# Reordering the seven half-size products of a fused MLP up-projection so that four of them accumulate in one PSUM bank

**Trace summary.** One profiled execution on the slowest core, in us unless ns is written; L12 is line 12 of the kernel. 1 busy time (PEld: TensorE's weight loads), 2 busy tenths in 40 slices (PEclk: granted clock), 3 DMA queues, 4 the chain that ended last, 5 costly groups with the idle time before them and its releaser, 6 DMA issues.

```text
span 981.8 us, 14885 instructions; the slowest of 8 cores (977.5 to 981.8 us)
## 1 busy us (share of the span) xinstructions
PE 968.1 (99%) x6086; PEld 915.3 (93%) x6086; DVE 622.5 (63%) x862; ACT 458.6 (47%) x728; POOL 105.1 (11%) x97
## 2 busy tenths in 40 slices
PE   8999999999999999999999999999999999999997
PEld 7899999999989999999999999999988899978885
DVE  5676677666867635763477446766543375579886
ACT  5612233334546512571157213753433454579975
POOL 0000000010133012401232014300000010000000
PEclk9999999999999999999999999999999999999999
DMA  8421111242112420242023212232153191287995
GB/s 263 165 66 43 55 54 65 65 162 75 44 47 83 129 87 22 86 130 84 24 86 118 99 44 65 68 127 86 65 180 115 59 301 57 68 294 248 339 319 186
DMA packets 32515, 114.73 MB, mean 117 GB/s; under 512 B 3920, under 2 KB 5072, under 8 KB 32320
## 3 DMA queue, kind: packets, MB, share of 16 engines
q1 hardware_dynamic: 29808, 103.30, 32.1%
q0 software_dynamic: 2496, 10.47, 3.4%
q10 hardware_dynamic: 144, 0.02, 0.0%
HBM read 113.25 MB, written 0.52 MB: 116 GB/s over the span
## 4 chain that ended last, share of the span: by engine, by line
PE 93%; DMA 3%; DVE 2%; ACT 1%; issue 0%; SPq 0%; ACTq 0%; DVEq 0%
PE PS L535 41%; PE PS L704 20%; PE PS L548 18%; PE PS L808 5%; DMA raw<-weights 3%; PE PS L880 2%; PE PS L540 2%; PE PS L870 1%; PE PS L857 1%; PE PS L855 1%; PE PS L590 1%; DMA M<-x_in 1%; DVE more L1339 0%; PE PS L617 0%; PE PS L614 0%; PE PS L603 0%
## 5 line engine op out<-in xcount | busy, mean ns | idle before, releaser
L1006 ACT CAST W_hi<-raw 128x1024 fp32r<-128x1024 f32 x92 | 96.1, 1050 | 152.9 <-PE PS L535 110.1
L535 PE MATMUL PS<-A_hi,W_hi 128*128 128x320 f32 x640 | 146.0, 309 | 0.0
L535 PE MATMUL PS<-A_lo,W_hi 128*128 128x320 f32 x640 | 145.8, 309 | 0.0
L535 PE MATMUL PS<-A_hi,W_lo 128*128 128x320 f32 x640 | 145.7, 309 | 0.0
L1339 DVE TENSOR_TENSOR W_lo<-raw,W_hi 128x1024 fp32r<-128x1024 f32 x92 | 112.1, 1221 | 45.4 <-ACT W_hi L1006 44.2
L535 PEld LDWEIGHTS PS<-A_lo,W_hi 128*128 128x128 f32 x640 | 107.1, 188 | 0.0
L535 PEld LDWEIGHTS PS<-A_hi,W_lo 128*128 128x128 f32 x640 | 107.0, 188 | 0.0
L535 PEld LDWEIGHTS PS<-A_hi,W_hi 128*128 128x128 f32 x640 | 106.9, 188 | 0.0
L991 ACT CAST W_hi<-raw 128x512 fp32r<-128x512 f32 x96 | 56.1, 620 | 80.5 <-PE PS L535 35.5
L1564 DVE TENSOR_TENSOR W_lo<-raw,W_hi 128x512 fp32r<-128x512 f32 x96 | 69.1, 737 | 38.0 <-ACT W_hi L991 38.0
L1669 DVE TENSOR_TENSOR M<-PS,R 128x640 f32<-128x640 f32 x32 | 26.4, 825 | 103.3 <-PE PS L535 103.3
(11 more groups left out here) (282 smaller groups left out, 2073.3 us busy)
## 6 DMA issues: line engine op xcount, KB each, us to landing
raw<-weights SPq DMA_DIRECT2D x140, 512.0 KB, 3.4
X<-weights SPq DMA_DIRECT2D x29, 512.0 KB, 11.3
in_g<-weights SPq DMA_DIRECT2D x18, 512.0 KB, 10.2
M<-bias_in POOLq DMA_DIRECT2D x13, 320.0 KB, 5.1
X<-x_in SPq DMA_DIRECT2D x8, 320.0 KB, 9.2
X<-x_in POOLq DMA_DIRECT2D x8, 320.0 KB, 8.9
M<-x_in SPq DMA_DIRECT2D x8, 192.0 KB, 8.9
M<-rot POOLq DMA_DIRECT2D x1, 1024.0 KB, 6.0
```

Source lines behind the costliest of these rows:

```text
L535: last = pe.matmul(PS[:, pair_of(c) + half, 0:width], w[:, P * k:P * (k + 1)], x[:, k, first + width * half:first + width * (half + 1)], s ...
L1006: act.copy(w_part(u, 0), landed_at(u)).then_inc(w_hi, 1)
```

**Timings so far.**

| what | value |
|---|---|
| time, median of 3 runs | 984.58 us (984.03 to 985.27) |
| profiled execution, its own time | 983.62 us |
| its span on the slowest core | 981.8 us (cores: 977.5 to 981.8) |
| TensorE busy (matmul) | 968.1 us, 99% of the span |
| VectorE busy | 622.5 us, 63% |
| ScalarE busy | 458.6 us, 47% |
| GpSimd busy | 105.1 us, 11% |
| mean granted TensorE clock, by core | 0.994 to 0.999 of full speed |
| products and their blocks, from the first up-projection on | about 271 to 650 us of the span |

**Reference program.**

```python
D_MODEL, SEQ, DEPTH, D_FF = 1024, 1024, 2, 4096

def squared_relu_mlp(h, w1, w2):
    return jnp.square(jax.nn.relu(h @ w1)) @ w2

def reference(x, mix_norm, ffn_norm, w_ffn_in, w_ffn_out, ...):
    for layer in range(DEPTH):
        h = rms_norm(x, mix_norm[layer])
        if layer % 2 == 0:
            x = x + retention_pool_mixer(h, ...)
        else:
            x = x + chunk_attention(h, ...)
        x = x + squared_relu_mlp(rms_norm(x, ffn_norm[layer]), w_ffn_in[layer], w_ffn_out[layer])
    return rms_norm(x, final_norm)
```

**Patch.** Before, a pair's products ran M1, M5, M6, M4 of the pair before, M2, M7, M3; the banks held M1 then M2, M5 then M3, and M6 then M7 then M4. After, the order is M1, M5, M2, M4 of the pair before, M6, M3, M7, and in the last pair of a block M1, M5, M4 of the pair before, M6, M2, M7, M3, M4. M1, M6, M7 and M4 accumulate in one bank, M5 and M3 in another, and M2 has one alone. The weights of M6, M7 and M4 are negated as they are split. Four reads of the banks per pair are ScalarE's (M1, M5, M6 and M4) where there were two (M1, M2), and three are VectorE's (M2, M3, M7) where there were five. The down-projection of a block starts after the reads of all of that block's products (`c12_made`, `q_read`, `c21_made`). The norm's sums and factor are taken at other places of the order, the squares' scratch tile gets a place of its own, and eight semaphores of a reload become two. GpSimd's weight sums (`sum_weights`) are not edited.

```diff
 SUMS = ("M5", "M7", "M6", "M3")
+MINUS = ("M6", "M7", "M4")
...
 def product_order():
 
     order = []
-    for j in range(PAIRS_FB):
-        order += [(j, "M1"), (j, "M5"), (j, "M6")] + [(j - 1, "M4")] * (j > 0) + [(j, "M2"), (j, "M7"), (j, "M3")]
-    return order + [(PAIRS_FB - 1, "M4")]
+    for j in range(PAIRS_FB - 1):
+        order += [(j, "M1"), (j, "M5"), (j, "M2")] + [(j - 1, "M4")] * (j > 0) + [(j, "M6"), (j, "M3"), (j, "M7")]
+    j = PAIRS_FB - 1
+    return order + [(j, "M1"), (j, "M5"), (j - 1, "M4"), (j, "M6"), (j, "M2"), (j, "M7"), (j, "M3"), (j, "M4")]
...
-                pool.dma_start(X[:, k, :], x_in[k, :, PRE:S]).then_inc(x_again[k], 16)
+                pool.dma_start(X[:, k, :], x_in[k, :, PRE:S]).then_inc(x_again[k // 4], 16)
...
-            def product(fb, j, name, bank, start, hi, lo, ready=None):
+            def product(fb, j, name, bank, start, of, ready=None):
 
                 x = PRODUCTS * fb + AT[j, name]
                 pe.wait_ge(up_ready, x + 1)
                 for m in range(PAIRS_FB):
...
-                    for i, (w, b) in enumerate(((0, hi(m)), (0, lo(m)), (1, hi(m)))):
+                    hi, lo = of(m)
+                    for i, (w, b) in enumerate(((0, hi), (0, lo), (1, hi))):
...
-            def up_m4(fb, j):
-
-                pe.wait_ge(c22_made, PAIRS_FB * fb + j + 1)
-                product(fb, j, "M4", 2, False, lambda m: T_hi[:, 2, m, :], lambda m: T_lo[:, 2, m, :], t4_ready)
+            def left(k):
+                return G_hi[:, k, t1], G_lo[:, k, t1]
+
+            def right(k):
+                return G_hi[:, k, t2], G_lo[:, k, t2]
+
+            def summed(i, m):
+                return T_hi[:, i, m, :], T_lo[:, i, m, :]
 
             for fb in range(FB):
-                for j in range(PAIRS_FB):
+                for j, name in ORDER:
                     pair = PAIRS_FB * fb + j
-                    c = C_MLP0 + 2 * KT * fb + 2 * j
-                    if j >= 2:
-                        pe.wait_ge(c11_read, pair - 1)
-                    product(fb, j, "M1", 0, True, lambda m: G_hi[:, 2 * m, t1], lambda m: G_lo[:, 2 * m, t1], first_ready)
-                    if j:
-                        pe.wait_ge(unit_read, c - 2 if j == 1 else c - 3)
-                    product(fb, j, "M5", 1, True, lambda m: G_hi[:, 2 * m, t2], lambda m: G_lo[:, 2 * m, t2], first_ready)
-                    if j >= 2:
-                        pe.wait_ge(unit_read, c - 2)
-                    product(fb, j, "M6", 2, True, lambda m: T_hi[:, 0, m, :], lambda m: T_lo[:, 0, m, :], t2_ready)
-                    if j:
-                        up_m4(fb, j - 1)
-                    pe.wait_ge(q_kept, pair + 1)
-                    product(fb, j, "M2", 0, False, lambda m: G_hi[:, 2 * m + 1, t1], lambda m: G_lo[:, 2 * m + 1, t1],
-                            b2_ready)
-                    pe.wait_ge(u_made, pair + 1)
-                    product(fb, j, "M7", 2, False, lambda m: T_hi[:, 1, m, :], lambda m: T_lo[:, 1, m, :], t3_ready)
-                    pe.wait_ge(v_made, pair + 1)
-                    product(fb, j, "M3", 1, False, lambda m: G_hi[:, 2 * m + 1, t2], lambda m: G_lo[:, 2 * m + 1, t2])
-                    if fb == 0 and j == 0:
+                    c = C_MLP0 + KT * fb
+                    if name == "M1":
+                        if j >= 2:
+                            pe.wait_ge(c21_made, pair - 1)
+                        product(fb, j, name, 0, True, lambda m: left(2 * m), first_ready)
+                    if name == "M5":
+                        if j == 1:
+                            pe.wait_ge(unit_read, c)
+                        if j >= 2:
+                            pe.wait_ge(c12_made, pair - 1)
+                        product(fb, j, name, 2, True, lambda m: right(2 * m), first_ready)
+                    if name == "M2":
+                        if j >= 2:
+                            pe.wait_ge(q_read, pair - 1)
+                        product(fb, j, name, 1, True, lambda m: left(2 * m + 1), b2_ready)
+                    if name == "M6":
+                        pe.wait_ge(q_kept, pair + 1)
+                        product(fb, j, name, 0, False, lambda m: summed(0, m), t2_ready)
+                    if name == "M3":
+                        pe.wait_ge(r_kept, pair + 1)
+                        product(fb, j, name, 2, False, lambda m: right(2 * m + 1))
+                    if name == "M7":
+                        pe.wait_ge(u_kept, pair + 1)
+                        product(fb, j, name, 0, False, lambda m: summed(1, m), t3_ready)
+                    if name == "M4":
+                        pe.wait_ge(c22_made, pair + 1)
+                        product(fb, j, name, 0, False, lambda m: summed(2, m), t4_ready)
+                    if fb == 0 and (j, name) == (0, "M7"):
                         norm_sums(1, WB, bank=0)
-                    if fb == 0 and j == 1:
+                    if fb == 0 and (j, name) == (1, "M7"):
                         norm_spread(1, WB, bank=0)
-                up_m4(fb, PAIRS_FB - 1)
                 if fb == 0:
                     pe.wait_ge(r_ready, 2)
+                pe.wait_ge(c12_made, PAIRS_FB * (fb + 1))
+                pe.wait_ge(q_read, PAIRS_FB * (fb + 1))
+                pe.wait_ge(c21_made, PAIRS_FB * (fb + 1))
                 for n in range(KT):
                     i = 2 * KT * fb + KT + n
-                    col_unit(U_MLP0 + i, C_MLP0 + i, A_hi, A_lo, first=0,
+                    col_unit(U_MLP0 + i, C_MLP0 + KT * fb + n, A_hi, A_lo, first=0,
                              ready=(lambda k, fb=fb: (a_ready, KT * fb + k + 1)) if n == 0 else None)
 
...
-                act.copy(blocks4(product_w(x, 0)), product_raw(fb, j, name)).then_inc(up_hi, 1)
+                act.activation(blocks4(product_w(x, 0)), product_raw(fb, j, name), ACT.Copy,
+                               scale=-1.0 if name in MINUS else 1.0).then_inc(up_hi, 1)
...
-                c_tile = (c1, c2)[n % 2][n // 2 % 2]
-                act.wait_ge(unit_read, C_MLP0 + 2 * KT * fb + n + 1)
-                cols = slice(0, WIN) if n % 2 else slice(HW, WIN)
-                link(act.activation(c_tile[:, cols], c_tile[:, cols], ACT.Relu))
+                pair, c_tile = PAIRS_FB * fb + n // 2, (c1, c2)[n % 2][n // 2 % 2]
+                if n % 2 == 0:
+                    act.wait_ge(q_read, pair + 1)
+                    act.wait_ge(c12_made, pair + 1)
+                    link(act.activation(c_tile, c_tile, ACT.Relu))
+                else:
+                    act.wait_ge(c22_made, pair + 1)
+                    act.wait_ge(c21_made, pair + 1)
+                    link(act.activation(c_tile[:, HW:WIN], c_tile[:, HW:WIN], ACT.Relu, scale=-1.0))
                 link(act.activation(c_tile, c_tile, ACT.Square))
                 act.copy(A_hi[:, n, :], c_tile).then_inc(a_hi, 1)
...
                         split_product(PRODUCTS * fb + i + EARLY)
                     elif i in (PRODUCTS - 4, PRODUCTS - 2):
                         split(U_MLP0 + 2 * KT * fb + KT + (i == PRODUCTS - 2))
+                    if name not in ("M2", "M3", "M7"):
+                        act.wait_ge(up_done, PRODUCTS * fb + i + 1)
                     if name == "M1":
                         if j >= 2:
-                            act.wait_ge(a_ready, KT * fb + 2 * j - 2)
-                        act.wait_ge(up_done, PRODUCTS * fb + i + 1)
-                        act.copy(c2[j % 2][:, 0:HW], up_ps(j, 0)).then_inc(q_kept, 1)
+                            act.wait_ge(a_ready, KT * fb + 2 * j - 3)
+                        act.copy(c1[j % 2][:, 0:HW], up_ps(j, 0)).then_inc(q_kept, 1)
                         if i == 0:
                             split_product(PRODUCTS * fb + EARLY - 1)
                             split_product(PRODUCTS * fb + EARLY)
                         if j:
                             tile_hi(fb, 2 * j - 2)
-                    if name == "M2":
-                        if fb == 0 and j == 0:
-                            act.wait_ge(ss_added, 2 * KT)
-                        act.wait_ge(up_done, PRODUCTS * fb + i + 1)
-                        act.activation(c1[j % 2][:, 0:HW], up_ps(j, 0), ACT.Relu).then_inc(c11_read, 1)
-                        if j:
-                            tile_hi(fb, 2 * j - 1)
-                    if fb == 0 and i == AT[1, "M6"]:
+                    if name == "M5":
+                        if j >= 2:
+                            act.wait_ge(a_ready, KT * fb + 2 * j - 2)
+                        act.copy(c2[j % 2][:, HW:WIN], up_ps(j, 2)).then_inc(r_kept, 1)
+                    if name == "M4":
+                        act.activation(c2[j % 2][:, 0:HW], up_ps(j, 0), ACT.Relu, scale=-1.0).then_inc(c21_made, 1)
+                    if name == "M6":
+                        act.copy(c1[j % 2][:, HW:WIN], up_ps(j, 0)).then_inc(u_kept, 1)
+                    if name == "M3" and j:
```

(53 more changed lines are left out.)

**Forecast.** The prediction took TensorE to bound the stage and summed -1.3 (first block's waits) + 3.2 (copy of the last M4) + 1.1 (norm_spread) = +3.0 us, to 987.6 us, range 985.2 to 990.2.

**After the run.** The kernel needs nearly the same time, 0.5% more.

The changed kernel took 989.32 and 989.69 us in its undisturbed executions, against 984.58 us before: a ratio of 1.005 (95% interval 1.0028 to 1.0071), or some 4.9 us slower. (In its other four executions cores of one die ran at a lower granted clock; they are left out.) The prediction was slower, 987.6 us, within 985.2 to 990.2.

The account below looks back on a forecast made before the run.

Parts of the forecast that it names:

- TensorE bounds the stage, and 2.3 us are all that the change can win: Products into down-projection: matmuls run without a gap; only the first block's two starting waits, 2.0 and 0.3 us, can go.
- The first block keeps about 1 us of waits, a gain of 1.3 us: Start of the first block: two links move from VectorE to ScalarE, M2 ahead of M6; gain 1.3 us.
- The copy of the last M4 costs 0.7 to 0.9 us a block, 3.2 in all: Down-projection start, four blocks: waits for ScalarE's 0.43 us copy plus drain, handoffs and weight load; 3.2 us in all.
- norm_spread waits about 1.1 us: Behind M7 of pair 1, once: 4.6 us of ScalarE and VectorE work against 3.5 us after M6; 1.1 us wait.
- The other products should hide their copies: Remaining products: ScalarE's two more copies per pair cause no wait, some 10.5 us of work in 12.3.
- the copy hides better, 984.9 us, no change: Block ends: M4's copy costs 0.4 us a block, norm_spread's factor is in time; +0.3 us; within 0.2% given 0.28.

**Why the prediction was right, and where its sizes were off.**

**The main cause.** The change made the kernel 4.9 us slower (989.3 to 989.7 against 984.58 us) because TensorE, which has no slack in this stage, was given eight new waits that cost it 8.0 us of issue time, where the old ones that it lost had cost 2.4. (Issue time is what the start of a matmul lies later than the steady 0.147 us after the one before.) The largest part, 3.8 us, is a wait that isn't needed: the first down-projection unit of each of the four blocks waits until ScalarE has copied the last product M4 out of its bank, though that unit writes two other banks. With only this wait moved behind the first unit, the ratio to the kernel before fell from 1.005 to 1.0018. With `norm_spread` (five small matmuls that need the next norm's factor) moved three products later as well it was 0.9981, and with ScalarE's `tile_hi` put ahead of a cast that waits for GpSimd, 0.9965 (0.9951 to 0.9978). So the new order of products with these three moves is a gain of 0.35%, and the three kinds of wait turn it into a loss.

**"TensorE bounds the stage, and 2.3 us are all that the change can win": right but for a side effect.** Before, TensorE waited in the products only at the start of the first block, 2.0 and 0.3 us, 2.74 us of issue time. With the new waits moved away, the kernel gained 0.0035 of the 982.64 us that the kernel before took beside it, 3.4 us. What goes beyond is the clock: behind the 2.0 us wait four of the eight cores of the kernel before ran at half clock for about 3 us (granted 0.50, 1.2 GHz in place of 2.4), which cost them another 1.55 us, and without the waits none did. On cores whose clock stayed full, products and blocks took 369.7 us before and on most cores 367.3 us without the new waits, 2.4 us less; on those with the dip they took 371.2 to 371.7 us before, so these won 3 to 4.

**"The first block keeps about 1 us of waits, a gain of 1.3 us": undersized.** Of the 2.74 us 0.35 are left, a gain of 2.4. In the kernel before, M7 waited 2.0 us of them. Now it needs no difference that VectorE makes late, only a copy by ScalarE, which came in time.

**"The copy of the last M4 costs 0.7 to 0.9 us a block, 3.2 in all": right, slightly small.** It cost 1.03 us of issue time in the first block and 0.91 in each of the others, 3.8 us. The parts are to be read from the timeline of the changed kernel at the end of the second block (start us, us, engine, instruction; core 7):

```profile
431.72 0.83 DVE L1655 TENSOR_TENSOR A_lo<-M,A_hi 128x640 fp32r<-128x640 f32 x1 [0.79 <-ACT A_hi L1161]
431.86 0.30 PE L707 MATMUL PS<-T_hi,W_lo 128*128 128x320 f32 x1
432.20 0.44 ACT L1186 ACTIVATE M<-PS 128x320 f32<-128x320 f32 x1 [0.51 <-PE PS L707]
...
432.84 0.53 PE L537 MATMUL PS<-A_hi,W_hi 128*128 128x320 f32 x2 [0.68 <-DVE A_lo L1655]
```

The last matmul runs out (0.30), ScalarE starts 0.04 later, copies (0.44), and 0.20 later TensorE starts: 0.98 us from start to start in place of 0.147. (The end of a matmul is modelled, so the split of the first 0.34 us is less sure than the sum.) The bracket names VectorE's `tile_lo`, which ended at 432.55, but with the wait for the copy moved away the whole idle was gone, and the next matmul started while that `tile_lo` still ran, which shows that the name was wrong. The same kind of wait added to the kernel before, where VectorE does the read, cost 1.35 us a block and a ratio of 1.0048.

**"norm_spread waits about 1.1 us": the wait was foreseen, its size was less than half.** It idled 2.4 us (2.65 of issue time). The prediction chained copy, cast, `tile_hi`, `tile_lo`, subtraction and reciprocal from the end of M6. The step that failed is the cast: it was taken to follow the copy of M6 at once. ScalarE's list in the changed kernel (start us, us, engine, instruction [idle before, releaser]):

```profile
292.12 0.43 ACT L1188 COPY M<-PS 128x320 f32<-128x320 f32 x1 [0.28 <-PE PS L707]
293.88 0.64 ACT L1008 ACTIVATE W_hi<-raw 128x512 fp32r<-128x512 f32 x1 [1.33 <-PE PS L707]
294.42 0.45 ACT L1159 ACTIVATE M<-M 128x320 f32<-128x320 f32 x1
294.90 0.74 ACT L1160 ACTIVATE M<-M 128x640 f32<-128x640 f32 x1
295.68 0.73 ACT L1161 CAST A_hi<-M 128x640 fp32r<-128x640 f32 x1
```

and VectorE's behind it:

```profile
296.44 0.83 DVE L1655 TENSOR_TENSOR A_lo<-M,A_hi 128x640 fp32r<-128x640 f32 x1 [0.95 <-ACT A_hi L1161]
297.18 0.68 DVE L1594 SCALAR_TENSOR_TENSOR W_lo<-raw,W_hi 128x512 fp32r<-128x512 f32 x1
297.78 0.18 DVE L1688 RECIPROCAL R_tok<-sd_tok 128x5 f32<-128x5 f32 x1
```

Before the cast at 293.88 ScalarE stood idle 1.33 us for TensorE. Two products' weights share a slot, and the code hands a slot on when the second of its two products is done, here M3 itself. So the chain begins at the end of M3, and 4.1 us stand against the 1.76 us of M7. The missing 1.33 us are the difference between 1.1 and 2.4. With `norm_spread` three products later the wait was gone.

**"The other products should hide their copies": wrong for one product.** M4 of pair 2 waited in blocks 2, 3 and 4, 1.6 us of issue time in all, a term that the prediction put at nothing. The sum of ScalarE's work, 10.5 us in 12.3, was not the question; its order was. In the changed kernel's second block:

```profile
414.72 0.41 ACT L1188 COPY M<-PS 128x320 f32<-128x320 f32 x1
416.91 0.63 ACT L1008 ACTIVATE W_hi<-raw 128x512 fp32r<-128x512 f32 x1 [1.78 <-POOL raw L487]
417.45 0.45 ACT L1159 ACTIVATE M<-M 128x320 f32<-128x320 f32 x1
```

The cast for M6 of pair 3, a product that runs one place earlier in the last pair than in the others, waits 1.78 us for GpSimd's sum; behind it stand `tile_hi`, then VectorE's `tile_lo`, and behind that the add of M7 that M4 needs. With `tile_hi` moved ahead of the cast M4 waited on no core, and the ratio fell by another 0.0016.

**The rival "the copy hides better, 984.9 us, no change"** did not come true: none of the new waits hid, and `norm_spread` did not find its factor in time.

Together: -2.4 + 3.8 + 2.65 + 1.6 = +5.65 us where +3.0 was forecast; the stage was 5.6 us longer on core 7 and the time 4.9 us. The direction and the two waits that were named are right by their mechanism. That the time lies in the range, 0.5 us under its upper end, is in part luck: the waits were forecast 3.75 us too small, and the gain, 1.1 us too small as well, took some of that back.

**What to carry to other kernels.**

When work is reordered on an engine without slack, list every new wait on it and walk back along the releaser's list, in order, until you reach something that the engine itself must finish: a weight slot that is freed in pairs put 1.33 us into a chain that looked free. A bank that the next stage doesn't write needs no wait there; putting such a wait one unit later was worth 0.32% here. And the releaser that a profile names is the last one before the start; where two ends lie 0.1 us apart, take one of the waits away before you believe the name.

**What the runs showed of the hardware.**

The granted clock fell behind the long waits on some cores, and there the wait cost some 1.5 us more. In the changed kernel, on core 0, around the wait before `norm_spread` (stretch: us, PE busy (matmuls), granted clock, DMA share, GB/s):

```profile
290.00:294.00 4.00, 4.00 (x29) 1.00 0.03 10
294.00:296.50 2.50, 0.38 (x3) 1.00 0.00 0
296.50:298.00 1.50, 0.98 (x8) 0.98 0.00 0
298.00:299.50 1.50, 1.50 (x8) 0.50 0.56 191
299.50:301.50 2.00, 2.00 (x9) 0.54 0.29 119
301.50:303.00 1.50, 1.50 (x13) 1.00 0.00 0
```

TensorE was nearly idle from 294 to 296.5 us, then busy, and from 298 to about 301.4 us it ran at 0.50, which is 1.2 GHz in place of 2.4. Over 296 to 304 us five of the eight cores of this run show a mean of 0.79 and three 1.00, core 7 among these. In the kernel before, four of the eight cores show the same dip behind the 2.0 us wait; on one of them matmuls started 0.267 us apart in place of 0.147 for about 3 us at 0.50, and the first block took 54.61 us on it against 53.06 on a core without the dip: 1.55 us. With `norm_spread` moved three products later, all eight cores stay at 1.00 between 276 and 304 us. The Trainium skill, page "TensorE: Matmul & The Clock Gate", section "Part 1: The HAM clock gate", names 1.2 and 2.4 GHz as the two levels of the clock gate, which goes by how busy the engine has been. The trace agrees, with 0.50 and 1.00 as its levels.

The time from the first product to the fourth block's first down-projection matmul, in the profiled execution of each kernel, keeps the dip apart from the rest:

| kernel | cores at full clock | cores with the dip in the first block |
|---|---|---|
| before | 369.7 us (4 cores) | 371.2 to 371.7 us (4) |
| changed | 374.9 to 375.3 us (3) | 376.5 to 377.5 us (5) |
| changed, wait at the blocks' ends moved | 371.2 to 371.9 us (4) | 373.2 to 373.9 us (4) |
| and `norm_spread` three products later | 368.8 to 370.0 us (8) | none |
| and `tile_hi` ahead of the cast | 367.3 to 368.1 us (8) | none |
| before, with a wait added at the blocks' ends | 375.0 to 375.5 us (5) | 376.6 to 376.9 us (3) |


VectorE's subtraction of 512 columns with two SBUF operands took 0.68 us alone and 1.78 us where GpSimd's add overlapped it, the plain and the negating form alike. The Trainium skill, page "SBUF — State Buffer", section "SBUF: two separate sides", states that VectorE and GpSimd share a pair of ports that one instruction holds as a whole while the other waits. The trace of the changed kernel agrees: VectorE's 1.78 us from 413.28 us reach 0.55 us past the end of GpSimd's add, which ran from 412.75 for 1.76 us, and the next one, 1.77 us from 415.59, reaches 0.54 us past the end of an add that ran from 415.21 for 1.61 us; so most of the 0.68 us came after GpSimd was done.
